# Streaming-encoder block on 8 cores: where VectorE's even products stand against its scans

**Trace summary.** How to read it: one execution, slowest core, us unless ns; L and a number is a source line. 1 busy time by engine, 2 the same in 40 slices (tenths; PEclk the granted TensorE clock), 3 DMA queues, 4 the chain that set the end, 5 groups by cost and what they waited for, 6 DMA issues and landing times.

```text
span 2014.1 us, 47850 instructions; the slowest of 8 cores (1997.6 to 2014.1 us)
## 1 busy us (share of the span) xinstructions
PE 1745.0 (87%) x16799; PEld 1088.1 (54%) x16799; DVE 1423.5 (71%) x2112; ACT 1216.5 (60%) x1761; POOL 235.4 (12%) x384
## 2 busy tenths in 40 slices
PE   2799998999898989989898987756999999999996
PEld 0465555555555555545545454424666666666663
DVE  1478999998888989999999999942343343344443
ACT  2356777788687878888888888842232233233232
POOL 1111121121121111010000000001011010101100
PEclk9899999999999999999999999978999999999998
DMA  9843335553352424033101024352122222222221
GB/s 219 188 109 63 73 75 97 88 88 71 55 84 34 96 35 95 21 64 52 38 12 17 2 44 152 116 194 69 58 89 61 70 99 69 72 90 77 71 66 42
DMA packets 112965, 156.72 MB, mean 78 GB/s; under 512 B 18568, under 2 KB 88712, under 8 KB 110688
## 3 DMA queue, kind: packets, MB, share of 16 engines
q1 hardware_dynamic: 62304, 113.34, 17.2%
q0 software_dynamic: 50432, 40.33, 15.7%
HBM read 181.38 MB, written 29.36 MB: 105 GB/s over the span
## 4 chain that ended last, share of the span: by engine, by line
PE 53%; DVE 21%; issue 13%; ACT 6%; DMA 3%; POOL 2%; DVEq 1%; SPq 1%; ACTq 0%; POOLq 0%
DVE HB L1291 14%; PE BG L1006 9%; PE Z L1020 8%; PE PX L957 7%; PE BG L846 4%; PE PX L974 4%; PE Z L942 4%; PE BG L815 4%; PE PX L1044 3%; PE PX L784 3%; DVE HB L1297 3%; PE BG L876 2%; DVE HB L1310 2%; ACT HB L1195 2%; ACT FB L1162 1%
## 5 line engine op out<-in xcount | busy, mean ns | idle before, releaser
L1291 DVE TENSOR_TENSOR_SCAN HB<-FB,HB 128x257 f16<-128x257 f32 x960 | 671.1, 746 | 55.1 <-ACT FB L1162 32.2
L1162 ACT ACTIVATE FB<-Z 128x1024 f32<-128x1024 f32 x544 | 560.7, 1031 | 115.2 <-DVE HB L1297 92.7
L957 PE MATMUL PX<-IDF,HB 128*128 128x128 f32 x2176 | 348.9, 285 | 104.4 <-DVE HB L1297 68.2
L1297 DVE TENSOR_TENSOR HB<-HB,FB 128x512 f16<-128x512 f16 x544 | 396.4, 729 | 0.0
L1169 ACT ACTIVATE ATS<-PX 128x512 f32<-128x512 f32 x544 | 327.7, 602 | 79.7 <-PE PX L957 71.7
L957 PEld LDWEIGHTS PX<-IDF,HB 128*128 128x128 f32 x2176 | 248.8, 145 | 224.2 <-issue 206.8
L1216 ACT ACTIVATE ATS<-BG 128x512 f32<-128x512 f32 x128 | 76.5, 597 | 334.8 <-PE BG L1006 334.8
L974 PE MATMUL PX<-ATS,BIG 128*64 128x128 f16 x4352 | 235.1, 230 | 4.1 <-ACT R L1142 1.7
L942 PE MATMUL Z<-BIG,QTB 64*128 64x512 bf16 x1088 | 217.5, 396 | 0.8 <-DVE QTB L1270 0.8
L1347 DVE TENSOR_TENSOR UT<-ATS 128x512 bf16<-128x512 f32 x64 | 44.3, 692 | 218.2 <-ACT ATS L1216 218.2
L974 PEld LDWEIGHTS PX<-ATS,BIG 128*64 128x64 f16 x4352 | 143.6, 110 | 100.0 <-issue 100.0
(11 more groups left out here) (113 smaller groups left out, 1688.7 us busy)
## 6 DMA issues: line engine op xcount, KB each, us to landing
BIG<-xk SPq DMA_DIRECT2D x64, 512.0 KB, 4.3
FB<-g_post SPq DMA_DIRECT2D x48, 512.0 KB, 4.4
XT<-xt POOLq DMA_DIRECT2D x32, 512.0 KB, 7.1
wuscr<-w_up POOLq DMA_DIRECT2D x32, 256.0 KB, 14.4
wdscr<-w_down POOLq DMA_DIRECT2D x32, 256.0 KB, 10.5
BIG<-wuscr SPq DMA_DIRECT2D x2, 4096.0 KB, 14.2
BIG<-wdscr SPq DMA_DIRECT2D x2, 4096.0 KB, 14.3
XT<-xk SPq DMA_DIRECT2D x11, 512.0 KB, 3.4
```

The costliest lines, as they stand in the source:

```text
L957: inst = e0.transpose(GT[:, (hh * 2 + j) * 128:(hh * 2 + j + 1) * 128], hw[k % 3][:, hh, 1 + 128 * j:129 + 128 * j], IDF[:, :])
L1162: e0.activation(out=fb[k % 3][:, :, 2:514], in_=Z[k % 2][:, :].rearrange("p (h t) -> p h t", h=2), func=AF.Sigmoid, scale=-0.125).then_inc ...
L1291: e0.tensor_tensor_scan(out=h[:, hh, 0:514:2], data0=f[:, hh, 0:514:2], data1=f[:, hh, 1:514:2], initial=init, op0=ALU.mult, op1=ALU.mult) ...
L1297: e0.tensor_tensor(out=h[:, :, 3:514:2], in0=h[:, :, 0:512:2], in1=f[:, :, 2:514:2], op=ALU.mult).then_inc(s_ge, 1)
```

**Old kernel.**

| | us |
|---|---|
| median of 3 runs | 2020.96 (2020.38 to 2024.89) |
| the profiled execution, its own time | 2016.14 |
| its span, first to last instruction, core 3 (the slowest) | 2014.1 |
| spans of the 8 cores | 1997.6 to 2014.1 |

**Task.**

```python
# for each block of 128 queries, all earlier keys
z = einsum('bqhd,bkhd->bhqk', qb, kb) * scale
mask = s_idx[None, :] < t_idx[:, None]
log_fail = where(mask, log_sigmoid(-z), 0.0)
after = cumsum(log_fail, axis=3, reverse=True) - log_fail
a = where(mask, exp(log_sigmoid(z) + after), 0.0)
out = einsum('bhqk,bkhd->bqhd', a, vb)
# behind the attention
mix = concatenate([y_pool, y_sb], -1) @ w_out;  h = x + rms_norm(mix, g_mix_post)
m = square(relu(rms_norm(h, g_mlp_pre) @ w_up)) @ w_down;  h = h + rms_norm(m, g_mlp_post)
h = h + sigmoid(h @ w_gate) * rms_norm(p @ w_ple, g_ple)
```

**Patch.** In the plan the item `even` of unit k-1 moves ahead of the item `scan` of unit k. The other engines have neither item, so their own order stays as it was. VectorE's order was scan k, even k-1, scan k+1, even k; it becomes even k-1, scan k, even k, scan k+1: each even product stands directly behind the two scans of its own unit.

```diff
@@ make_plan
     for k in range(-2, N_UNITS + 4):
         if 0 <= k - 2 < N_UNITS:
             plan.items.append(("turn", k - 2))
+        if 0 <= k - 1 < N_UNITS:
+            plan.items.append(("even", k - 1))
         if 0 <= k < N_UNITS:
             plan.items.append(("scan", k))
-        if 0 <= k - 1 < N_UNITS:
-            plan.items.append(("even", k - 1))
         if 0 <= k + 1 < N_UNITS:
             plan.items.append(("sig", k + 1))
```

**Effect.** The edit cost 1.9% of the run time.

The changed kernel takes 2060.58 us (median; 2056.93 to 2063.45) against 2021.6 us for the kernel before: a ratio of 1.0188, with a 95% interval of 1.0174 to 1.0203. The change costs 39 us.

A forecast was written before the change was run, and what follows sets the result against it. VectorE was taken to bound the attention, alone from 900 us on and together with TensorE before. A cost of 120 us less 70 us of absorbed waits gave +50 us, so 2071 us, range 2038 to 2100.

The forecast's parts named there:

- The size for one unit: On VectorE, each unit of two scans and an even product gets 0.19 to 0.26 us longer, say 0.22.
- the lost overlap: The even product on VectorE no longer starts 0.09 us before the scans' recorded end.
- the short form: Smaller gap, 0.10 us of 0.10 to 0.17, between VectorE's own last result and the next instruction, which waits for it.
- The number of units: All 544 units of the attention pay 0.22 us each, 120 us in all.
- all of the cost lies on the path: The 120 us over 544 units of the attention fall all on VectorE.
- 36 us that nothing could absorb: Part of the 120 us on VectorE lying between 900 and 1200 us, where nothing can absorb it.
- The recovered waits: Even products finished 1.30 us earlier let other engines run ahead; 70 of 85 us of VectorE's waits absorbed, mostly before 900 us.
- The sum: Whole kernel: 120 - 70 = +50 us, nearly all before the token stage; slower had chance 0.88.
- The way to a faster kernel: In the attention, only the 0.10 us gap counts, 54 us, and all 85 us of waits fill: 1990 us; faster 0.08.

The follow-up runs named there:

- the place alone: Changed order, but each even product takes its scan values from the unit before, so values are wrong; 1989.7 us, ratio 0.9848 to the kernel before.

**Why the prediction was right, and where its terms were off.**

**The cause.** The change makes VectorE wait for its own last result: wherever no other work lies between them, the even product now starts directly behind the scan that it reads. With that wait taken away, by giving the even product the scan values of the unit before, the same order took 1989.7 us; with it, 2060.6 us; the kernel before takes 2021.6. In ratios to the kernel before this is 0.985 (0.981 to 0.989) against 1.019 (1.017 to 1.020): the own wait costs 3.4% of 2021.6 us, 69 us, and the earlier release, which is what is left of the change without the wait, gives back 31 us. These two make up the loss of 38 to 39 us because one is measured from where the other ends; an independent test is the wait put into the old order, with no earlier release, and it cost 64 us (ratio 1.031, 1.022 to 1.041). The granted clock does not explain the loss: between 900 and 1200 us it is 0.99 before and after, and the same 148 units take 297.3 us before and 319.9 after. The kernel without the wait computes other values, and whether the values themselves change the time was not tried; a kernel with right values and one scan between the scans and their even product had no such wait either, kept a period of 1.93 us, and took 2000.0 us.

**The size for one unit was right.** The prediction took 0.22 us for each pair of scans and its even product: a gap of 0.10 to 0.17 us behind the recorded end, as additions behind the attention showed it where they read VectorE's last result, and the lost overlap of 0.09 us. The even product started 0.09 us ahead of the scans' end before and 0.10 us behind it after, and the median of the plain periods (scans and even product alone on VectorE) rose from 1.92 to 2.14 us. Of the gap only the short form, 0.10 us, appeared in the timeline of the loop; together with the lost overlap that is 0.19 us, and the even product, whose mean grew from 729 to 751 ns, adds 0.02. The Trainium skill, in "VectorE: DVE Perf Modes", section "The DRAIN you can't avoid", reports a chain of copies that took the same time with a semaphore on each as with one on the last, and its section "Rules for kernel authors" advises to minimize the count of operations and not the semaphores. Carried over to waits for VectorE's own results, this would make the change cost nothing. The measurement here differs and decides: with the wait on the operation directly ahead a period takes 2.14 us, with the same operations in the same order and the wait satisfied earlier 1.91.

**The number of units was wrong.** The prediction charged 0.22 us to all 544 units, 120 us, as if each even product stood directly behind its scans. But only 422 periods are plain. In the other 121 VectorE has evaluations of fills or side work to do, and in the new order these stand between the scans and the even product and cover the wait: periods with one fill evaluation kept their median (2.53 and 2.52 us). That leaves 422 x 0.22 = 93 us. Of these 69 reached the time. The other 24 fell into time in which VectorE would have waited for another engine, and 19 of them can be seen there: in the same order the scans' waits for sigmoids and transposes were 38.6 us without the own wait and 19.4 us with it. The prediction's claim that all of the cost lies on the path was therefore too strong. In the mean of the eight cores the own wait took 20 us in the first ten query blocks, where VectorE and TensorE are both about 90% busy and 138 plain periods would give 30, and 49 us in the last six, where 283 would give 62. Between 900 and 1200 us, where the prediction had 36 us that nothing could absorb, the change cost 23 us (297.3 to 319.9).

**The recovered waits were oversized too.** The prediction expected 70 of 85 us of VectorE's waits for other engines to be absorbed by the earlier release. The earlier release alone gave 31 us. Without the own wait the scans' waits for sigmoids and transposes went from 56.5 to 38.6 us only. VectorE's wait for the fills, TensorE's projections for the next block, did not shrink (21.9 us before, 27.0 us then); by the program a fill does not depend on the even product, and TensorE is about 90% busy in that stretch. These waits fell together by 13 us, and where the rest of the 31 us comes from was not traced.

**The sum came out by two errors of opposite sign.** The prediction had 120 - 70 = +50 us, and 69 - 31 = +38 was measured. The predicted cost was 51 us too high and the predicted gain 39 us too high. The way of the change, and the wait as its cause, were foreseen; that the time came within 10 us of the predicted one is in good part luck.

**The way to a faster kernel** that the prediction named, 1990 us, wanted only the gap of 0.10 us for each unit, without the lost overlap, and all 85 us of waits filled. Neither happened: the lost overlap counts with the gap (0.19 us from start to start), and the scans' waits were filled by a third.

**Beyond the sum.** In the changed kernel the scans' waits for other engines fell from 56.5 to 19.4 us, which looks like the recovered waits that were predicted. With the own wait alone, in the old order and with no earlier release, they fell as well, to 22.4 us, in a kernel that was 64 us slower than before. So most of that fall comes with a slower VectorE, and is no gain.

**What to carry to other kernels.**

On VectorE here, an instruction that waits for what the same engine wrote last loses the overlap with it, 0.09 us, and starts 0.10 us after its recorded end. Where the engine is the limit, try one independent instruction of it between the two: the old order had two scans between, more than was needed, and with one scan between the kernel was 20 us faster than before, which fits the result being released one scan earlier. Count only the places where nothing stands between the two already. A drop in an engine's waits is a gain only if its work per unit has not grown; compare its period, and test the two effects apart.

**What the runs showed of the hardware.**

The cost of the own wait appears with both kinds of operation in this kernel. The 128x512 float16 product starts 0.10 us behind the recorded end of the scans, in 418 of its 422 cases. The 128x1024 float32 additions behind the attention start 0.10 us behind the end of what they read in 15 of 48 cases, and 0.17 us in 32; why they differ was not tried. The list of waits hardly shows it: the changed kernel's view names 1.8 us of idle time before the even products as ended by the scans, while the whole idle time of VectorE before them is 45.4 us. The kernel before had none, and the same view of it stands first:

```profile
L1297 DVE TENSOR_TENSOR HB<-HB,FB 128x512 f16<-128x512 f16 x544 | 396.4, 729 | 0.0
L1297 DVE TENSOR_TENSOR HB<-HB,FB 128x512 f16<-128x512 f16 x544 | 408.7, 751 | 45.4 <-DVE HB L1291 1.8
```

In the column behind the last bar stand the idle time just before the group and the part of it with the commonest releaser. Most of the gaps of 0.10 us have no releaser in the view, though the 422 of them are 42 of the 45.4 us. One scan between writer and reader (0.75 us long, 0.65 us from its start to the next start) hid the wait completely: the even product started 0.08 us before the recorded end of that scan. The even product itself took 0.02 us longer behind its own wait, 751 ns in the changed order and 750 in the old one against 729 in the kernel before and 727 with the place alone; why was not tried.
